# Sums of squares on GpSimd, expert rows fetched by an indirect transfer, and a reordered branch stage in a two-layer diffusion backbone

### Which function is being tuned?

```python
def rms_norm(x, g):
    y = xf * lax.rsqrt(jnp.mean(xf * xf, axis=-1, keepdims=True) + EPS)
    return (y * g.astype(jnp.float32)).astype(x.dtype)

def merge(branches, gate_cols, w_branch, w_out):
    gates = jax.nn.sigmoid(gate_cols.reshape(gate_cols.shape[:-1] + (N_BRANCH, D_MODEL)))
    acc = gates[..., 0, :] * (branches[0] @ w_branch[0])
    for i in range(1, N_BRANCH):
        acc = acc + gates[..., i, :] * (branches[i] @ w_branch[i])
    return acc @ w_out

def moe_swiglu(h, router_w, router_b, w1, w3, w2):
    logits = (h @ router_w + router_b).astype(jnp.float32)
    top_v, top_i = lax.top_k(logits, TOP_K)
    p = jax.nn.softmax(top_v, axis=-1)
    combine = jnp.sum(jax.nn.one_hot(top_i, N_EXPERTS, dtype=jnp.float32) * p[..., None], axis=-2)
    out = combine[..., 0:1] * swiglu(h, w1[0], w3[0], w2[0])
    for e in range(1, N_EXPERTS):
        out = out + combine[..., e:e + 1] * swiglu(h, w1[e], w3[e], w2[e])
    return out

for layer in range(DEPTH):
    h = rms_norm(x, g_norm1[layer]) * (1.0 + sc1) + sh1
    x = x + g1 * merge(mixers(h), ...)
    h = rms_norm(x, g_norm2[layer]) * (1.0 + sc2) + sh2
    x = x + g2 * channel_mixer(h, layer, ...)
```

### What was edited?

- Norms 1 to 3 (the second of layer 0, the first and second of layer 1): GpSimd adds the squares of chunks 0 to 5 into one tile, and TensorE multiplies that tile and chunks 6 and 7 with the ones; three chunks' products instead of eight. ScalarE's squares wait for GpSimd's additions instead of TensorE's products.
- Experts 1 to 7: the token rows are stored in a DRAM tensor once. For each expert TensorE multiplies `gat` with the token numbers as well as with the weights, VectorE copies both columns, and GpSimd issues an indirect transfer of 128 rows of 4 KB into `grow`. The products of `gat` with the rows and ScalarE's copy to `grow` are gone; the weights' product moves from the down part to unit 4 of the up part.
- In the branch stage behind retention ScalarE evicts gate unit 1 ahead of the group norm's root and of two branches' high parts, and VectorE makes the low parts of gate unit 1 earlier and of gate unit 3 behind the last branch's. High parts of branches 6 and 7 are made a unit earlier.
- The turned modulation rows of layer 1 move from units 0 and 1 to units 1 and 2; in layer 0 the last mixing unit's next parts are made after attention item 3 instead of 1.

```diff
+SUMMED = KC - 2
 ...
-            def mean_square(k, c, slot, T, first, final):
-
-                pe.wait_ge(squares, (k - 1) * KC + (c + 1))
+            def mean_square(k, c, T):
+
+                added = c == SUMMED - 1
+                if added:
+                    pe.wait_ge(sq_added, k * (SUMMED - 1))
+                else:
+                    pe.wait_ge(squares, (k - 1) * KC + (c + 1))
                 for b in range(T // P):
-
-                    last = mm(psB[:, 0, b:b + 1], (tmp if k == 2 else sqr)[:, slot, b * P:(b + 1) * P], ones[:, 0:1],
-                              first and b == 0, final and b == T // P - 1)
+                    x = sqsum[k][:] if added else (tmp if k == 2 else sqr)[:, c % 2]
+                    last = mm(psB[:, 0, b:b + 1], x[:, b * P:(b + 1) * P], ones[:, 0:1], added and b == 0, c == KC - 1 and b == T // P - 1)
                 last.then_inc(meansq, 1)
...
-                        if k == 1 and not (first and s == 0):
-
-                            mean_square(2, i * 2 + (s - 1), 1 - s, TOK, first, False)
+                        if k == 1 and i * 2 + s >= SUMMED:
+                            mean_square(2, i * 2 + (s - 1), TOK)
...
-                    if l and u < 2:
-                        turn_rows(MOD_BLOCKS + 1 + u, 1, psB[:, 1])
+                    if l and u in (1, 2):
+                        turn_rows(MOD_BLOCKS + u, 1, psB[:, 1])
...
                             for c in (2 * u - 2, 2 * u - 1):
-                                mean_square(2 * l + 1, c, c % 2, T, c == 0, False)
+                                if c == SUMMED - 1:
+                                    mean_square(2 * l + 1, c, T)
...
-                    def gather_rows(n, banks):
-
-                        pe.wait_ge(gat_ready, n + 1)
-                        for h in range(2):
-                            cols = slice(h * 512, (h + 1) * 512)
-                            for k, part in enumerate((tokhi, toklo)):
-                                for b in range(LBLK):
-                                    last = mm(banks[:, h, :], gat[:, b, :], part[:, b, cols], k + b == 0, k + b == LBLK)
-                        last.then_inc(gathered, 1)
...
-                    def weigh(n, col):
-
+                    def weigh(n, cols):
+
+                        pe.wait_ge(gat_ready, n + 1)
                         for b in range(LBLK):
                             w_ = rout[:, 0, b, ds(n, 1)] if not isinstance(n, int) else rout[:, 0, b, n:n + 1]
-                            last = mm(col, gat[:, b, :].bitcast(F32), w_, b == 0, b == LBLK - 1)
+                            last = mm(cols[:, 0:1], gat[:, b, :].bitcast(F32), w_, b == 0, b == LBLK - 1)
+                        if not isinstance(n, int) or n:
+                            for b in range(LBLK):
+                                last = mm(cols[:, 1:2], gat[:, b, :].bitcast(F32), token_ids[:, b:b + 1], b == 0, b == LBLK - 1)
                         last.then_inc(cw_ready, 1)
...
-                        pe.wait_ge(gathered_placed, n * 2 + 1)
+                        pe.wait_ge(grow_landed, n * 16)
                         for c in range(KC):
...
+                            if u == 4 and not final:
+                                weigh(e + 1, psB[:, 0, 510:512])
                         if not first:
+                            if not final:
+                                pe.wait_ge(cw_placed, e + 2)
                             scatter(0, e - 1)
...
-                            if j == 1 and not final:
+                            if j == 2 and not final:
+                                pe.wait_ge(cw_placed, e + 2)
                                 if not first:
                                     pe.wait_ge(scattered_added, e * 2)
-                                gather_rows(e + 1, psB)
-                                weigh(e + 1, psA[:, 1, 511:512])
-                            if j == 2 and not final:
                                 turn_gathered(e + 1)
...
+            def add_squares(k):
+
+                T = blocks_of(k // 2 if k % 2 else 0) * P
+                total, x = sqsum[k][:, 0:T], (tmp if k == 2 else sqr)[:, :, 0:T]
+                for c in range(1, SUMMED):
+                    pool.wait_ge(squares, (k - 1) * KC + (c + 1))
+                    if c > 1:
+                        pool.wait_ge(sq_added, (k - 1) * (SUMMED - 1) + c - 1)
+                    nc.gpsimd.tensor_tensor(total, x[:, 0] if c == 1 else total, x[:, c % 2], ALU.add).then_inc(sq_added, 1)
...
+            for b in range(LBLK):
+                pool.wait_ge(tok_rows_ready, LBLK + b + 1)
+                pool.dma_start(rows_of[b * P:(b + 1) * P, :], tokf[:, b, :]).then_inc(rows_stored, 16)
+            pool.wait_ge(rows_stored, 16 * LBLK)
+            for n in range(1, NEXP):
+                pool.wait_ge(cw_placed, n + 1)
+                pool.wait_ge(gathered, n + 3)
+                if n > 1:
+                    pool.wait_ge(grow_landed, 16 * (n - 1))
+                nc.gpsimd.indirect_dma_start(out=grow[:], out_offset=None, in_=rows_of[:],
+                                             in_offset=bass.IndirectOffsetOnAxis(ap=slot_ids[:, :1], axis=0)).then_inc(grow_landed, 16)
+            pool.wait_ge(grow_landed, 16 * (NEXP - 1))
...
-                if not free:
-                    act.wait_ge(meansq, (k - 1) * KC + (c - 1))
+                if 2 <= c < SUMMED:
+                    act.wait_ge(sq_added, (k - 1) * (SUMMED - 1) + max(c - 2, 1))
+                elif c >= SUMMED:
+                    act.wait_ge(sq_added, k * (SUMMED - 1) - (KC - 1 - c))
...
-                    if n == 1:
+                    if n == (2 if l else 3):
                         next_hi(first_mix[l] + MIX_UNITS - 1, 1)
...
-                        if first and j == 1:
-                            root(l * ROOTS + ROOT_GN, stat[:, 0, 0:T // P * NH])
-                            act.wait_ge(br_turned, 4 * l + 2)
-                            branch_his((0, 1), psB)
-                        if first and j == NBR:
+                        if first and j == NBR - 1:
                             act.wait_ge(br_turned, 4 * l + 4)
                             branch_his((6, 7), psA)
...
                             f(gates[:, u, :, 0:T], psA[:, 2 * (u % 2):2 * (u % 2) + 2, 0:T], ACT.Sigmoid).then_inc(gates_taken[l], 1)
+                        if first and j == 1:
+                            root(l * ROOTS + ROOT_GN, stat[:, 0, 0:T // P * NH])
+                            act.wait_ge(br_turned, 4 * l + 2)
+                            branch_his((0, 1), psB)
...
                 branch_los(l, nb * P, (2, 3, 4, 5), attnT, 0)
+                next_lo(first_group[l] + 1, 1)
                 dve.wait_ge(root_ready, l * ROOTS + ROOT_GN + 1)
...
                 branch_los(l, nb * P, (0, 1), psB, 4)
-                for u in range(1, NBR):
-                    next_lo(first_group[l] + u, u % 2)
+                next_lo(first_group[l] + 2, 0)
                 branch_los(l, nb * P, (6, 7), psA, 6)
+                next_lo(first_group[l] + 3, 1)
...
                 def weights_of_slots(n):
                     dve.wait_ge(cw_ready, n + 1)
...
+                        dve.wait_ge(grow_landed, n * 16 - 16)
+                        V.tensor_copy(c, psB[:, 0, 510:511])
+                        V.tensor_copy(slot_ids[:], psB[:, 0, 511:512]).then_inc(cw_placed, 1)
```

More of the change, by code:

```diff
@@ L232, in build_program @@
         toklo = at("toklo", [P, LBLK, D], F32R, region + 12 * UNIT + 8 * D + 4 * LBLK * D)
-        tokf = at("tokf", [P, LBLK, D], F32, region + 12 * UNIT + 8 * D + 4 * LBLK * D)
         sqrow = at("sqrow", [P, D], F32, base + 24 * UNIT + 4 * KC * TOK + 4 * 1024)
+        sqsum = [None] + [at(f"sqsum{k}", [P, TOK], F32, region2 + 4 * x) for k, x in ((1, 6144), (2, 3584), (3, 5376))]
         shift_row = at("shift_row", [P, D], F32, region2 + 4 * 7168)
@@ L238, in build_program @@
         eupT_lo = at("eupT_lo", [P, EXP_CHUNKS, P], F32R, hregion + 4 * DFE)
+        tokf = at("tokf", [P, LBLK, D], F32, hregion + 4 * DFE)
         yhi = at("yhi", [P, D], F32R, hregion + 8 * DFE)
@@ L291, in build_program @@
         stat = sb("stat", [P, 3, 24])
+        slot_ids = sb("slot_ids", [P, 1], mybir.dt.int32)
+        token_ids = sb("token_ids", [P, LBLK])
         negmax = sb("negmax", [P, 16])
@@ L294, in build_program @@
         sinkexp = sb("sinkexp", [P, 16])
+        rows_of = nc.dram_tensor("rows_of", (SEQ, D), F32, kind="Internal").ap()
         psA = ctx.enter_context(nc.psum_tensor("psA", [P, 4, 512], F32))
@@ L309, in build_program @@
         modm_used = sem("modm_used")
-        modf_landed = [sem(f"modf_landed{k}") for k in range(2)]
         mod_summed = sem("mod_summed")
@@ L338, in build_program @@
         meansq = sem("meansq")
+        sq_added = sem("sq_added")
         spread_ready = sem("spread_ready")
@@ L410, in build_program @@
         gat_ready = sem("gat_ready")
```

(62 more changed lines are left out.)

### Where does the old version spend its time?

How to read it: one execution, slowest core, us unless ns; L and a number is a source line. 1 busy time by engine, 2 the same in 40 slices (tenths; PEclk the granted TensorE clock), 3 DMA queues, 4 the chain that set the end, 5 groups by cost and what they waited for, 6 DMA issues and landing times.

```text
span 1748.0 us, 25985 instructions
## 1 busy us (share of the span) xinstructions
PE 1684.9 (96%) x9721; PEld 1452.4 (83%) x9721; DVE 1148.0 (66%) x1477; ACT 840.3 (48%) x1108; POOL 23.0 (1%) x46
## 2 busy tenths in 40 slices
PE   4999999999989999999989999999999999999998
PEld 2998688888878888888879889998888888888887
DVE  4545646344535774476455665756788888888887
ACT  5423643222224332222343564345777777777774
POOL 0000000000000000000000000000000000000000
PEclk9999999999999999999989999998999999999999
DMA  8665102332224653486233315555898998998994
GB/s 315 218 220 210 45 18 80 107 98 89 94 71 144 192 174 91 122 290 209 85 104 115 92 50 168 165 153 177 305 353 324 354 331 325 353 331 326 352 332 179
DMA packets 209206, 339.17 MB, mean 194 GB/s; under 512 B 13761, under 2 KB 152537, under 8 KB 202977
## 3 DMA queue, kind: packets, MB, share of 16 engines
q1 hardware_dynamic: 201424, 295.24, 49.8%
q0 software_dynamic: 5920, 42.47, 6.7%
q10 hardware_dynamic: 1776, 0.27, 0.1%
HBM read 336.89 MB, written 1.05 MB: 193 GB/s over the span
## 4 chain that ended last, share of the span: by engine, by line
PE 90%; DVE 6%; DMA 1%; ACT 1%; issue 1%; SPq 1%; DVEq 0%; ACTq 0%
PE psA L633 69%; PE psB L633 19%; DMA raw<-w_in 1%; DVE wlo L1659 1%; PE psA L1166 1%; DVE negmax L1864 1%; PE psB L772 1%; DVE elo L1659 0%; ACT whi L1316 0%; DVE tmp L1659 0%; PE psB L1143 0%; DVE hf L1770 0%; SPq L450 0%; PE psB L725 0%; DVE mix L1659 0%
## 5 line engine op out<-in xcount | busy, mean ns | idle before, releaser
L1316 ACT ACTIVATE whi<-raw 128x1024 fp32r<-128x1024 f32 x212 | 212.9, 1052 | 605.8 <-PE psA L633 542.9
L1659 DVE TENSOR_TENSOR wlo<-raw,whi 128x1024 fp32r<-128x1024 f32 x212 | 250.1, 1221 | 294.0 <-ACT whi L1316 293.1
L1659 DVE TENSOR_TENSOR elo<-eraw,ehi 128x896 fp32r<-128x896 f32 (+2 forms) x384 | 395.9, 1086 | 54.3 <-ACT ehi L1316 53.5
L1316 ACT ACTIVATE ehi<-eraw 128x896 fp32r<-128x896 f32 (+2 forms) x384 | 342.8, 945 | 121.7 <-PE psA L633 69.2
L633 PE MATMUL psA<-hhi,whi 128*128 128x512 f32 (+1 forms) x864 | 311.8, 361 | 4.9 <-DVE hlo L1784 2.9
L633 PE MATMUL psA<-hlo,whi 128*128 128x512 f32 (+1 forms) x864 | 310.8, 360 | 0.0
L633 PE MATMUL psA<-hhi,wlo 128*128 128x512 f32 (+1 forms) x864 | 310.8, 360 | 0.0
L633 PE MATMUL psA<-ehi,ghi 128*128 128x512 f32 (+1 forms) x512 | 188.9, 369 | 0.8 <-DVE elo L1659 0.8
L633 PEld LDWEIGHTS psA<-hhi,whi 128*128 128x128 f32 x864 | 164.7, 191 | 29.5 <-issue 3.2
L633 PE MATMUL psA<-elo,ghi 128*128 128x512 f32 (+1 forms) x512 | 189.2, 370 | 0.0
L633 PE MATMUL psA<-ehi,glo 128*128 128x512 f32 (+1 forms) x512 | 188.8, 369 | 0.0
(11 more groups left out here) (300 smaller groups left out, 2456.7 us busy)
## 6 DMA issues: line engine op xcount, KB each, us to landing
eraw<-moe_w SPq DMA_DIRECT2D x256, 448.0 KB, 5.0
raw<-w_in SPq DMA_DIRECT2D x104, 512.0 KB, 4.7
eraw<-moe_w SPq DMA_DIRECT2D x96, 512.0 KB, 5.8
raw<-ffn_w SPq DMA_DIRECT2D x60, 512.0 KB, 4.1
modffn<-w_mod POOLq DMA_DIRECT2D x24, 1024.0 KB, 5.2
modmix<-w_mod POOLq DMA_DIRECT2D x16, 1024.0 KB, 6.4
modfirst<-w_mod SPq DMA_DIRECT2D x8, 1024.0 KB, 16.6
raw<-w_branch SPq DMA_DIRECT2D x16, 512.0 KB, 4.4
```

The lines of the kernel that those rows point to most:

```text
L1316: return nc.scalar.activation(out, in_, func, **k)
L1659: return V.tensor_tensor(out, a, b, op)
```

### What were the times without the change?

| | |
|---|---|
| time, median of 3 | 1745.65 us (1744.88 to 1746.3) |
| the profiled execution's own time | 1749.93 us |
| its span | 1748.0 us |
| TensorE (PE) busy | 1684.9 us, 96% |
| VectorE (DVE) busy | 1148.0 us, 66% |
| ScalarE (ACT) busy | 840.3 us, 48% |
| GpSimd (POOL) busy | 23.0 us, 1% |
| granted TensorE clock | 0.983 |
| moved by the DMA queues | 339.17 MB, mean 194 GB/s |

### What was expected?

The prediction took TensorE to bound the kernel where the change acts (busy 65.4 of 65.4 us in an expert). Savings of 10.6 + 10 + 2.5 less 1.5 us made 21.6 us, giving 1724 us, between 1716 and 1736.

### Did it help?

Run time went down by 1.7%.

The changed kernel takes 1718.7 us (median, 1716.96 to 1718.91) against 1745.97 us of the kernel before beside it: 27.3 us less, a ratio of 0.9833 with a 95% interval of 0.9821 to 0.9845, so faster beyond the noise.

What follows compares the result with a forecast made beforehand.

Steps and rivals of the forecast that it cites:

- the mean squares: Norms 1 to 3: five of eight chunks' products with the ones leave TensorE, 4.25 + 4.25 + 2.1 = 10.6 us saved.
- the gather: Expert loop: row products of 1.93 us go, token-number products of 0.5 us come; 1.4 us over seven experts, 10 us saved.
- the reordering: Layer 1's retention stretch: new order of evictions and parts shortens waits for wlo, an estimated 2.5 us back.
- new waits: Norms: GpSimd's additions stand ahead of each norm's last chunks and cost perhaps 1.5 us.
- the two large terms: The savings on TensorE from the mean squares, 10.6 us, and from the gather, 10 us.
- little room: Expert loop: transfers need 351 GB/s, which one expert reached at a share of 0.95; expected to hold, barely.
- The way to slower: Expert loop: the 128-row fetch and weight transfers delay each other, TensorE waits 4 us in seven experts, 28 us: 1752 us.

### Why was the prediction right, and where its terms were off?

The forecast was 1724 us within 1716 to 1736, by TensorE's instructions and waits: 10.6 us for the mean squares, 10 us for the gather, 2.5 us for the reordering, less 1.5 us of new waits, 21.6 us in all. The kernel measured 1718.7 us, 27.3 us less than before. The direction and the mechanism of the two large terms held; the sum was 5.7 us short, by a little in each of them, by the clock in the reordered stage, and by a moved line that it left out.

**Main cause.** TensorE was busy nearly all the time where the change acts, and the change takes instructions from it. Of the 27.3 us, the gather's products, with ScalarE's copy, cost 10.9 us when they alone were put back (1729.6 us against 1718.7), and the sums of squares 9.7 us when they alone were put back (1728.4 us). These two are three quarters of it. The reordered branch stage was worth 3.0 us (1721.7 us with the old order) and the later weight parts in the attention 1.9 us (1720.6 us); the moved modulation rows were worth nothing measurable (1718.5 us). The five sum to 25.3 us. What is missing to 27.3 lies within the uncertainty: the 95% intervals of the ratios reach 2.1 us to either side for the changed kernel and 3.5 to 3.9 us for the kernels with a part put back. The 3.0 and 1.9 us are smaller than these. They rest on single times that do not overlap (1720.6 to 1722.6 and 1719.6 to 1721.7, against 1717.0 to 1718.9 for the changed kernel) and on the stretches of the traces below.

**The gather: right, too small.** The prediction took 1.93 us off per expert for the row products, put 0.5 us on for the token numbers, and came to 1.4 us in each of seven. The traces show a period of the expert loop of 63.77 us instead of 65.47, 1.70 us less. The missing 0.3 us is a wait: ahead of the gather TensorE had waited about 0.27 us in each expert for VectorE to empty the PSUM banks that the products wrote (waits for its `moe` sum of 4.0 us over six periods before, 2.4 us after). Taking the products out took their wait out too. Such a short wait is not seen where a row shows the products alone.

**The mean squares: near, with each part a little off.** 10.6 us less 1.5 us of waits, 9.1 us, was foreseen; putting the products back cost 9.7 us by the medians and 9.97 us in the traces (3.55 + 4.76 + 1.66). In norm 1 five chunks were worth 4.36 us, 0.87 each where 0.85 was foreseen, and TensorE waited 0.81 us for GpSimd's last addition. In norm 2 no such wait came, and each chunk was worth 0.95 us: the products with the ones themselves, 0.78 us, and another 0.17 us by which a unit of 30 large products was slower behind the break. In norm 3 it was 1.66 us where 2.1 was foreseen before waits; a new wait there was 0.23 us, for ScalarE's `hf`. So the new waits were 1.0 us and not 1.5.

**The reordering: the mis-sized term.** 2.5 us were foreseen for layer 1's branch stage alone, an estimate set beside three pieces of VectorE's `wlo` on the chain (2.36, 2.28 and 2.01 us) and not worked out from them; that it came near is partly luck. With the old order put back alone, that stage was 3.69 us longer in the trace. TensorE waited 1.95 us for a gate unit's `wlo`, and the 48 products behind that wait took 7.53 us at a granted clock of 0.77, where 48 of the unbroken run take 5.76 us at 1.00. The prediction did not price this fall of the clock, 1.77 us and nearly as much as the wait, though the chain of the kernel before has the same 48 products in 7.53 us. The last `wlo` piece gave nothing: TensorE waited 1.71 us for the last branch's `brlo` behind it, and in the changed kernel waits 1.55 us for another VectorE operation in the same place. Layer 0's branch stage gave nothing either, as its stretch was 83.92 us in either order.

**The term left out.** The diff also moved the next weight parts in the attention, from item 1 to item 3 in layer 0 and to item 2 in layer 1, and the prediction's sum had nothing for it. In layer 0 VectorE's two low parts, 2.27 us, stood in the serial chain of short attention items, and TensorE waited 2.0 us behind them. With the old place alone layer 0's stretch was 2.90 us longer, and layer 1's 0.26 us. Of the 2.90 us, 1.33 are idle time of TensorE and 1.57 its products at a lower clock: behind the wait 36 instructions took 5.28 us at 0.68, against 3.76 at 1.00. The high parts on ScalarE moved as well; they were not in that chain, and ScalarE waited 2.90 us for VectorE right behind them.

**The transfers: the limit was farther than was said.** The prediction gave the expert loop "little room" at 351 GB/s, since 350 at a share of 0.95 was the most that one expert had shown (the mean of six was 339 at 0.92). The loop ran at 355 GB/s and 0.96, and with the rows fetched twice at 364 GB/s and 0.98, with the same 63.8 us period and TensorE busy throughout. A rate that an expert reached while TensorE set the pace was no ceiling of the transfers. Where the ceiling lies was not tried.

**The way to slower did not come.** It was a fetch that TensorE waits for, 4 us an expert. One fetch landed 7.9 us after its issue (median of seven), and was wanted some 30 us after it in the first expert (issued at 1213.6, turned at 1243.3). Two in turn fitted as well. The Trainium skill, page "DMA: Bandwidth & Descriptors", section "Anatomy of one DMA — SWDGE (gpsimd) path", gives a transfer issued by GpSimd as 2.0 us plus its bytes at 436 GB/s, which for 0.52 MB is an estimate of 3.2 us. The trace has 7.9 us, in a loop whose transfer engines are busy at 0.96; the measurement decides.

**Profiled spans and medians.** The spans of the two profiled executions differ by 32.8 us, the medians by 27.3. The profiled execution of the kernel before took 1749.93 us, 4.0 us over its median of 1745.97, and that of the kernel after 1.7 us less than its own. In the trace of before 1.4 us more went in one piece of layer 1's first units, where the granted clock was 0.81 against 1.00 in the kernel with the modulation rows put back, which does the same work in the same order there, and 1.6 us at the very end, where it was 0.83 against 0.97. These 3.0 us and the stretches of the traces with a part put back (squares 9.97, gather 10.18 + 2.21, branch stage 3.69, attention 2.90 + 0.26, modulation rows 0.56) make 32.8 us, all of the difference between the two spans. Why the medians differ by 27.3 us is explained by the 3.0 us in part; 2.5 us are open.

### What carries over to other kernels?

Where one engine is busy throughout a stretch, price a change by the step from the start of what precedes to the start of what follows, in the timeline, so that the wait ahead of a group and the slower restart behind it are in the price. Small products put among large ones cost more than their own time (0.95 us where 0.78 us were theirs). A wait of TensorE can cost nearly twice its length, when the granted clock falls behind it (1.95 us of wait and 1.77 us of slower products): look at the time of the products behind a wait as well as at the wait. Work for a later stage (the low part of a weight on VectorE) belongs where the engine has slack in that very stretch, whatever its share of the whole span; read each moved line of a diff, as the one that seems minor may sit in a serial chain.

### What did the runs show of the hardware?

GpSimd's additions and VectorE's operations slowed each other. In norm 1 of the kernel after, `wlo` (128 x 1024, two operands in SBUF) took up to 2.3 us beside an addition, where it takes 1.2 us alone. From the view of that tile, after and then before:

```profile
L1693 DVE TENSOR_TENSOR wlo<-raw,whi x4: 1211/1762/2311, 484.5 to 496.5; 128x1024 fp32r<-128x1024 f32 x4
```

```profile
L1659 DVE TENSOR_TENSOR wlo<-raw,whi x4: 1214/1216/1218, 489.2 to 503.1; 128x1024 fp32r<-128x1024 f32 x4
```

In the stretch from 450 us through norm 1 VectorE ran 51 instructions with either kind of sums, and was busy for 34.8 us with GpSimd's and 32.6 us with TensorE's. The long `wlo` started at 496.51 us beside an addition that ended at 497.75, and lost 1.1 us, nearly the whole rest of that addition. The next addition started at 497.88, while this `wlo` ran until 498.82, and took 2.07 us where the one before took 1.33. By the Trainium skill, page "SBUF — State Buffer", section "Who interferes with whom", a VectorE operation with two SBUF inputs and a GpSimd operation that reads SBUF exclude each other for the whole instruction; the trace agrees with that to within 0.2 us. VectorE's loss was not on the path, but GpSimd's was, as the chain at norm 1 of the kernel after shows:

```profile
496.41 1.34 POOL sqsum L1305
497.88 2.08 POOL sqsum L1305
500.01 1.05 PE psB L640 x8
```

The last addition was 0.74 us longer than the one before it, and TensorE waited 0.81 us for it. By these two rows an estimate of that wait without the collision is 0.1 us; no run tried it.

TensorE's granted clock fell behind some waits and not behind others. It was 0.77 over the 7.53 us behind a wait of 1.95 us, and 0.68 over the 5.28 us behind one of 2.00 us. Behind a wait of 1.89 us it was 0.81 in the kernel before and 1.00 in the kernel with the modulation rows put back. These means lie between the two levels, 1.2 GHz (0.5) and 2.4 GHz (1.00).
